# A second 4 MB place for the down weights in a mixture-of-experts loop, filled by DMA and copied by VectorE and ScalarE

### Which function is being tuned?

```python
def moe_ffn(h, w_router, b_router, w_gu, b_gu, w_down, b_down):
    ...
    logits = (hf @ w_router + b_router).astype(jnp.float32)
    top_vals, top_idx = lax.top_k(logits, TOP_K)          # TOP_K = 4
    gates = jax.nn.softmax(top_vals, axis=-1)
    ...
    def expert_block(args):
        xb, e = args                                      # e: one of 32 experts
        gu = xb @ w_gu[e] + b_gu[e]                       # 1024 x 2048
        gate = jnp.minimum(gu[:, :D_EXPERT], SWIGLU_LIMIT)
        up = jnp.clip(gu[:, D_EXPERT:], -SWIGLU_LIMIT, SWIGLU_LIMIT)
        glu = gate * jax.nn.sigmoid(SWIGLU_ALPHA * gate)
        return ((up + 1.0) * glu) @ w_down[e] + b_down[e] # 1024 x 1024
    ...
    ys = ys.astype(jnp.float32) * row_w[:, None]
    out = jax.ops.segment_sum(ys, row_tok, num_segments=T)
```

### Which lines change?

Four areas of 1 MB (`staged`) are laid into SBUF where the mixer's tiles and the expert's tiles lay; those tiles are moved or share a place (`hid` is `act_u`, `y_c` is `x_tok`, `hidT_c` is `act_gc`). The down weights of expert 0 still go straight to the ring. Those of every later expert are loaded into `staged`, the ones of expert 1 ahead of expert 0's own weights, and at the head of the expert's turn VectorE copies pieces 0 and 1 and ScalarE pieces 2 and 3 from `staged` to the ring. TensorE waits for the copies (`moved`) instead of the loads, and SyncE issues the staged loads of the expert after as the copies free the areas, behind the four gate and up pieces of the expert before that. The versions for over 160 tokens on VectorE and ScalarE, four rounds one after the other in the code, become loops.

```diff
+STAGE = HEAP - TT * 320 - 4 * UNIT
...
+        staged = [heap[:, STAGE + UNIT * j:STAGE + UNIT * (j + 1)] for j in range(4)]
...
+        stage_in = [signal(f"stage_in{j}", 16) for j in range(4)]
+        moved = {"dve": signal("moved_by_dve", 2), "act": signal("moved_by_act", 2)}
...
+            def load_staged(e, j):
+                sp.dma_start(staged[j], down_rows(e)[:, j // 2, j % 2, :]).then_inc(stage_in[j].sem, 16)
...
             exp_names = [name for name, _ in EXPERT]
+            last_of("s7")
+            for j in range(4):
+                load_staged(1, j)
             load_expert(0, after_mixer, exp_names[0:2] + exp_names[4:8] + exp_names[2:4])
-            with sp.Fori(0, NE - 1) as e:
-                load_expert(e + 1, after_expert(e), exp_names)
+            with sp.Fori(0, NE - 2) as e:
+                load_expert(e + 1, after_expert(e), exp_names[0:4])
+                for j in range(4):
+                    by = moved["dve" if j < 2 else "act"]
+                    sp.wait_ge(by.sem, by.at(j % 2 + 1, e + 1))
+                    load_staged(e + 2, j)
+            load_expert(NE - 1, after_expert(NE - 2), exp_names[0:4])
...
+            def down_arrived(e, j):
+                by = moved["dve" if j < 2 else "act"]
+                pe.wait_ge(by.sem, by.at(j % 2 + 1, e))
...
                     if r == 0 and k % 2 == 0:
-                        pe.wait_ge(exp_in[f"dn{k // 2}"].sem, exp_in[f"dn{k // 2}"].at(16, e))
+                        down_arrived(e, k // 2)
...
             def expert(e, rounds):
+                if rounds == R:
+                    with act.Fori(0, R) as r:
+                        single(e, r, 1)
+                    return
...
+            for j in (2, 3):
+                act.wait_ge(exp_in[f"dn{j}"].sem, 16)
+            f(router[:, 0, 62:63], router[:, 0, 60:61], ACT.Copy).then_inc(moved["act"].sem, 2)
             with act.Fori(0, NE) as e:
+                with act.If(e >= 1):
+                    for j in (2, 3):
+                        act.wait_ge(stage_in[j].sem, stage_in[j].at(0, e))
+                        f(piece(exp_stream, f"dn{j}", 1)[:, 0, :], staged[j], ACT.Copy).then_inc(moved["act"].sem, 1)
                 by_count(act, e, expert)
...
+            for j in (0, 1):
+                dve.wait_ge(exp_in[f"dn{j}"].sem, 16)
+            v.tensor_copy(router[:, 0, 61:62], gsum[:, 0, 0:1]).then_inc(moved["dve"].sem, 2)
             with dve.Fori(0, NE) as e:
+                with dve.If(e >= 1):
+                    for j in (0, 1):
+                        dve.wait_ge(stage_in[j].sem, stage_in[j].at(0, e))
+                        dve.wait_ge(dn_used.sem, dn_used.at(j + 1, e))
+                        v.tensor_copy(piece(exp_stream, f"dn{j}", 1)[:, 0, :], staged[j]).then_inc(moved["dve"].sem, 1)
                 by_count(dve, e, expert)
```

More of the change, by code:

```diff
@@ L53 @@
 GU = 4
+STAGE = HEAP - TT * 320 - 4 * UNIT
 SPLIT = 2 * DT * T + 4 * UNIT + 2 * FT * T
+BIAS = STAGE - 2 * 512 - 2 * FEW
 STOP = None
@@ L273, in build @@
         f_hi, f_lo = sb("f_hi", [P, FT, T], F32R), sb("f_lo", [P, FT, T], F32R)
-        sb("between", [P, 16384 - LRING])
+        sb("between", [P, RING + BIAS - LRING - SPLIT])
         bias_pair = sb("bias_pair", [P, 2, 512], F32R)
@@ L364, in build @@
         scale1, scale2 = take(8), take(8)
+        vtok = take(TT, P)
+        decay, decay2 = take(4), take(4)
+        small_done = take(1)
+        mod_rows = take(512)
+        w_rg = take(2 * 4, 64)
+        small = take(64)
+        stat = take(8, 2, NH)
+        attnT = take(4, T)
+        w_route = take(DT, NE)
+        b_down = take(D)[0:NE, :]
+        probs = take(NH, 384)
+        pT = take(2, 384)
+        assert take.areas[0][1] <= STAGE, take.areas
+        take = Carve()
+        take.areas[0][1:] = [STAGE, STAGE + 4 * UNIT]
         qT = take(4, T)
         kT = take(2, T)
-        vtok = take(TT, P)
         xr = take(4, 3 + T)
@@ L372, in build @@
         lru_t = take(4, T)
[L373 to L384, removed]
         xn = sq
@@ L390, in build @@
         sq_lru, sq_attn = lru_t, hT[:, 0:4, :]
-        sq_x1 = heap[:, 7500:7500 + DT * T].rearrange("p (a b) -> p a b", a=DT)
+        sq_x1 = flat_probs[:, 0:DT * T].rearrange("p (a b) -> p a b", a=DT)
         bias_cols = qT.rearrange("p a b -> p (a b)")[:, 0:512]
-        bias_raw = lru_a.rearrange("p a b -> p (a b)").rearrange("p (a b) -> p a b", a=2)
+        bias_raw = hT[:, 4:8, :].rearrange("p a b -> p (a b)").rearrange("p (a b) -> p a b", a=2)
         logits = attnT[0:NE, 0, :]
@@ L434, in build @@
         xgT = take_e(4, 2, FEW)
-        act_g, act_u, act_s = take_e(512), take_e(512), take_e(512)
-        hid, hidT, y_sb = take_e(512), take_e(512), take_e(512)
+        hidT, y_sb = take_e(512), take_e(512)
         sg_both = take_e(2 * T)
         sgT, sgC = sg_both[:, 0:T], sg_both[:, T:2 * T]
+        act_g, act_u, act_s = take_e(512), take_e(512), take_e(512)
         xgC = take_e(4, 2, FEWER)
-        act_gc, act_uc, act_sc, hid_c, hidT_c = take_e(T), take_e(T), take_e(T), take_e(T), take_e(T)
-        y_c = take_e(512)
+        act_gc, act_uc, act_sc = take_e(T), take_e(T), take_e(T)
+        hid, hid_c, hidT_c = act_u, act_uc, act_gc
+        y_c = x_tok
         pick, pickg = take_e(TT, T), take_e(TT, 2 * T)
         gateT = take_e(T)
-        expert_end = take_e.areas[0][1]
+        assert take_e.areas[0][1] <= BIAS, take_e.areas
+        staged = [heap[:, STAGE + UNIT * j:STAGE + UNIT * (j + 1)] for j in range(4)]
         router_at = HEAP - TT * 320
-        assert expert_end <= router_at, (expert_end, router_at)
         router = heap[:, router_at:HEAP].rearrange("p (a b) -> p a b", a=TT)
@@ L680, in _, with down_rows @@
                              bias_rows.rearrange("e (b f n) -> f e b n", b=2, f=2)[g % 2]).then_inc(bias_in.sem, 16)
+            def down_rows(e):
+                return dram["w_down"][e].rearrange("(f c p b) n -> p c f (b n)", f=2, c=2, b=2)
+            def load_staged(e, j):
+                sp.dma_start(staged[j], down_rows(e)[:, j // 2, j % 2, :]).then_inc(stage_in[j].sem, 16)
             def load_expert(e, free, names):
                 gu = dram["w_gu"][e].rearrange("(q p b) n -> p q (b n)", p=P, b=2)
-                dn = dram["w_down"][e].rearrange("(f c p b) n -> p c f (b n)", f=2, c=2, b=2)
+                dn = down_rows(e)
                 for name in names:
@@ L700, in free @@
                     j = int(name[2])
-                    if name.startswith("gu"):
-                        return (gu_used.sem, gu_used.at(j + 1, e)) if j < GU - 1 else (up_full.sem, up_full.at(R, e))
-                    return (dn_used.sem, dn_used.at(j + 1, e)) if j < 3 else (y_full.sem, y_full.at(R, e))
+                    return (gu_used.sem, gu_used.at(j + 1, e)) if j < GU - 1 else (up_full.sem, up_full.at(R, e))
                 return free
             exp_names = [name for name, _ in EXPERT]
+            last_of("s7")
+            for j in range(4):
+                load_staged(1, j)
             load_expert(0, after_mixer, exp_names[0:2] + exp_names[4:8] + exp_names[2:4])
-            with sp.Fori(0, NE - 1) as e:
-                load_expert(e + 1, after_expert(e), exp_names)
+            with sp.Fori(0, NE - 2) as e:
[5 more added lines that the diff above has]
+            load_expert(NE - 1, after_expert(NE - 2), exp_names[0:4])
             if stop == "moe":
@@ L1269, in double @@
                     if r == 0:
-                        pe.wait_ge(exp_in[f"dn{j}"].sem, exp_in[f"dn{j}"].at(16, e))
+                        down_arrived(e, j)
                     for k in (2 * j, 2 * j + 1):
@@ L1305, in _ @@
             for d in range(DT):
-                mm(acc[d], b_down[:, P * d:P * (d + 1)], gateT[0:NE, :], start=d % 2 == 0, stop=False,
-                   skip_group_check=True)
+                last = mm(acc[d], b_down[:, P * d:P * (d + 1)], gateT[0:NE, :], start=d % 2 == 0, stop=False,
+                          skip_group_check=True)
+            last.then_inc(dn_used.sem, 3)
             pe.wait_ge(slots_ready.sem, 2)
@@ L2321, in expert @@
             def expert(e, rounds):
[L2322 to L2326, removed]
+                if rounds == R:
+                    with dve.Fori(0, R - 1) as r:
+                        single(e, r, 1, False)
+                    single(e, R - 1, 1, True)
+                else:
+                    for r, at, u, pair in passes(rounds):
+                        if pair:
+                            double(e, at, u)
+                        else:
+                            single(e, at, u, at + u == R)
                 dve.wait_ge(sg_full.sem, sg_full.at(R, e))
```

### What did one profiled run look like?

How to read it: one execution, slowest core, us unless ns; L and a number is a source line. 1 busy time by engine, 2 the same in 40 slices (tenths; PEclk the granted TensorE clock), 3 DMA queues, 4 the chain that set the end, 5 groups by cost and what they waited for, 6 DMA issues and landing times.

```text
span 2084.7 us, 31267 instructions
## 1 busy us (share of the span) xinstructions
PE 2015.4 (97%) x12364; PEld 1316.7 (63%) x12365; DVE 905.9 (43%) x1591; ACT 641.8 (31%) x972; POOL 56.3 (3%) x65
## 2 busy tenths in 40 slices
PE   9999999989999999999999999999999999999999
PEld 6864333333333333333333599889999999799999
DVE  3522221212221122112212466876885549776874
ACT  1422110111111111111111335544654344635553
POOL 0000000000000000000000220000000020000000
PEclk9999999999999999999999999999999999999999
DMA  9786999479999999999999554324564644235553
GB/s 348 286 329 280 426 425 405 167 287 429 424 426 425 427 427 426 425 427 427 425 392 427 187 168 142 122 82 142 182 205 139 185 132 142 82 122 162 188 187 112
DMA packets 186467, 580.52 MB, mean 278 GB/s; under 512 B 21472, under 2 KB 138976, under 8 KB 150400
## 3 DMA queue, kind: packets, MB, share of 16 engines
q1 hardware_dynamic: 186368, 579.08, 71.7%
HBM read 577.74 MB, written 1.31 MB: 278 GB/s over the span
## 4 chain that ended last, share of the span: by engine, by line
PE 75%; DMA 17%; DVE 4%; ACT 3%; issue 1%; SPq 0%; ACTq 0%; DVEq 0%
DMA ring<-in_w_gu 16%; PE bank L1108 16%; PE bank L1116 7%; PE bank L817 4%; PE bank L1374 4%; PE bank L1375 3%; PE bank L1376 3%; PE bank L1607 3%; PE bank L1609 3%; PE bank L1608 3%; PE bank L898 2%; PE bank L1068 2%; PE bank L1054 2%; PE bank L1623 2%; PE bank L1625 1%; PE bank L1624 1%
## 5 line engine op out<-in xcount | busy, mean ns | idle before, releaser
L1108 PE MATMUL bank<-ring,heap 128*64 128x512 f32 x2112 | 473.9, 601 | 23.3 <-DMA ring<-in_w_gu 23.3
L1108 PEld LDWEIGHTS bank<-ring,heap 128*64 128x64 f32 x2112 | 146.4, 138 | 329.0 <-issue 282.0
L2262 DVE TENSOR_SCALAR heap<-bank 128x256 f32<-128x256 f32 x66 | 25.0, 420 | 681.5 <-PE bank L1108 681.5
L1116 PE MATMUL bank<-ring,heap 128*64 128x512 f32 x1120 | 249.5, 596 | 0.3 <-DVE heap L2319 0.3
L1760 ACT ACT_TABLE_LOAD x32 | 41.1, 1283 | 497.6 <-DVE heap L2262 497.6
L1374 PE MATMUL bank<-h_hi,w_hi 128*128 128x256 f32 x640 | 186.2, 291 | 1.2 <-DVE w_lo L2394 1.2
L2589 DVE TENSOR_TENSOR w_lo<-ring,w_hi 128x2048 fp32r<-128x2048 f32 (+1 forms) x64 | 142.4, 2226 | 98.8 <-ACT w_hi L1966 98.8
L1607 PE MATMUL bank<-h_hi,w_hi 128*128 128x256 f32 x640 | 181.7, 284 | 2.3 <-DVE w_lo L2589 2.3
L1375 PE MATMUL bank<-h_lo,w_hi 128*128 128x256 f32 x640 | 183.2, 286 | 0.0
L1376 PE MATMUL bank<-h_hi,w_lo 128*128 128x256 f32 x640 | 183.0, 286 | 0.0
L1608 PE MATMUL bank<-h_lo,w_hi 128*128 128x256 f32 x640 | 181.1, 283 | 0.0
(11 more groups left out here) (363 smaller groups left out, 3014.6 us busy)
## 6 DMA issues: line engine op xcount, KB each, us to landing
ring<-in_w_gu SPq DMA_DIRECT2D x128, 2048.0 KB, 19.6
ring<-in_w_down SPq DMA_DIRECT2D x128, 1024.0 KB, 18.1
ring<-in_ffn_w_up SPq DMA_DIRECT2D x44, 1024.0 KB, 7.6
ring<-in_w_in SPq DMA_DIRECT2D x32, 1024.0 KB, 8.1
ring<-in_w_ada SPq DMA_DIRECT2D x24, 1024.0 KB, 11.4
ring<-in_ffn_w_down SPq DMA_DIRECT2D x16, 1024.0 KB, 5.3
ring<-in_w_out SPq DMA_DIRECT2D x8, 1024.0 KB, 5.0
ring<-in_w_in SPq DMA_DIRECT2D x3, 2048.0 KB, 26.7
```

What stands on the lines that cost most here:

```text
L1108: last = mm(psum[g][both[f], :], gu_input(xgT, k), wt[:, g, f, :], start=False, stop=k == DT - 1, skip_group_check=True)
L1116: last = mm(psum[bank][FEW * f:FEW * f + n, :], x[:, o:o + n], wt[:, 512 * f:512 * (f + 1)], start=k == 0, stop=k == DT - 1)
```

### How long did it take before?

| what | value |
|---|---|
| time, median of 3 | 2083.56 us (2082.75 to 2085.18) |
| time of the profiled execution | 2086.45 us, span 2084.7 us |
| TensorE matmul busy | 2015.4 us, 97% of the span |
| VectorE busy | 905.9 us, 43% |
| ScalarE busy | 641.8 us, 31% |
| moved by DMA | 580.52 MB, mean 278 GB/s |
| chain of waits, share by engine | PE 75%, DMA 17%, DVE 4%, ACT 3%, issue 1% |

### Did it help?

The edit hardly moved the run time (+0.17%).

| | median | range | runs |
|---|---|---|---|
| before | 2084.52 us | 2081.68 to 2088.29 | 18 |
| after | 2088.53 us | 2082.94 to 2094.84 | 18 |

The ratio is 1.0017, with a 95% interval of 1.0011 to 1.0024: slower by 2.3 to 5.0 us. From the first expert's start to the last one's start it took 971.8 us in place of 966.7.

A forecast was written before the change was run, and what follows sets the result against it. In the expert loop TensorE (27.3 us per expert) and the loads (29.5 us) were taken as nearly level. Nearly nothing off the waits, hidden copies and 1 to 2 us of empty queue summed to plus 1 us: 2084.5 us, range 2074 to 2095.

The forecast's parts named there:

- The new place is for weights that nobody waits for: Expert loop: the extra 4 MB hold down weights, which TensorE never waits for; nearly nothing off 23.3 us of w_gu waits.
- A queue that is empty at the loop's start and behind the long expert: Load queue: staged loads issue about 4 us later, mostly hidden by some 15 us of queue; cost 1 to 2 us.
- The copies are hidden: Expert's head: two copies per engine, 1.86 us each, fit in 13.88 us before anything needs ScalarE; no cost.
- The sum, plus 1 us: Whole kernel: nearly nothing off the waits, copies hidden, 1 to 2 us at the queue; plus 1 us, 2084.5 us.
- The rival, that 4 MB of lead are worth 9.8 us: Expert loop: the 4 MB ahead become lead, 9.8 us out of 23.3 us of waits, 2074 us; chance of faster 0.22.

### Why was the prediction right on the side and short on the size?

The forecast was plus 1 us, 2084.5 us in a range of 2074 to 2095; measured were 2088.53 us after against 2084.52 before, slower by 2.3 to 5.0 us. The main cause of these is ScalarE's pair of copies at the expert's head. In the one expert of 32 that begins with a wide and a narrow round run together (up to 64 and up to 32 tokens; called the expert of two rounds) they stand in front of the gathered input, and lengthen that expert from 49.4 to 52.6 us. With the same four copies all on VectorE it takes 49.5 us and the kernel 1.0005 of before (0.9994 to 1.0016); with all four on ScalarE it takes 57.3 us and the kernel 1.0092. A second, smaller loss, 2.0 us, lies behind the long expert, the one of three rounds.

Point by point:

- **The new place is for weights that nobody waits for, so nothing comes off TensorE's 23.3 us of waits for gate and up weights.** Right. These waits went from 23.3 to 24.8 us, and the down product waited for no load before or after. The 4 MB loaded ahead of the loop stand for one expert's down weights. Behind them, each gate and up piece still has as many bytes in front of it, and its own place is freed by the same matmul. When one of four down pieces per expert was left out, 1.05 of 12.58 MB, those waits vanished and the kernel took 0.9873 of its time: the bytes set them. At about 426 GB/s, 12.58 MB take 29.5 us against 27.3 us of TensorE's work per expert, and a place in SBUF takes none of these bytes away.
- **A queue that is empty at the loop's start and behind the long expert loses 1 to 2 us.** Right, at the upper end. Behind the long expert the last staged load went out at about 469.8 in place of 465.1 us, the DMA share from 460 to 470 us fell from 1.00 to 0.81, and the stretch from the long expert's end to the expert of two rounds took 579.0 us in place of 577.0. At the loop's start the loss was 0.4 us.
- **The copies are hidden, since ScalarE is needed only after 13.88 us of gate and up product.** This step failed. It was read from experts of one round, where it holds. The version with two rounds asks ScalarE for a gathered input after one of its eight steps, and TensorE wants it after two: in the trace of before, the gather's matmuls start at 1014.44 us, 1.9 us of them, when the expert began at 1012.08. ScalarE had 3.63 us free there. The two copies alone, 3.71 us, would have fitted nearly; in front of them stood a table load of 1.28 us, for which the sum had no term. The wait went from 0.32 to 1.82 us, and the granted clock behind it to 0.71 of full for 5 us, where it had been 1.00; the two groups of matmuls behind the wait took 1.6 us longer in the chain (1.87 to 3.02 and 1.00 to 1.48 us). A wait longer by 1.5 us cost 3.2 us.
- **The sum, plus 1 us,** was therefore short mainly by that one term: 2.0 us at the queue and 3.2 us at this expert, 5.2 us by the stages of one execution each, with 3.5 us (2.3 to 5.0) measured over the whole kernel. That it stayed in the range all the same is in part luck: the input has one expert of 32 that begins this way, and it cost 3.2 us by itself. The loops in the version for over 160 tokens, alone, gave 1.0001 (0.9991 to 1.0012).
- **The rival, that 4 MB of lead are worth 9.8 us,** failed in both places. With the place given to the first two gate and up pieces I expected 9.8 us from it and found 1.5 us in the stretch behind the long expert, and a kernel at 1.0017: the next load then waits for the place of the third piece, and went out 14.0 us into the expert instead of 6.6, with 12.8 us of empty queue in that expert's first 20 us in place of 7.6. What lead is worth depends on when the next load may start, and not on the room alone.

On the table load: the Trainium skill, page "ScalarE activation tables: per-element evaluation and per-set limits", section "Table sets in the compiler and the runtime", says that the back end places the table loads per block. The trace agrees: the copies stand in a block of their own at the loop's head, and 31 loads of 1283 ns were added there, one for each of 31 experts.

### What carries over to other kernels?

More room ahead of a loop that is bound by its loads pays only if it takes bytes out from in front of the load that is waited for, or lets the queue start earlier; ask for each piece which matmul frees its place and which wait it ends. Work put at a loop's head costs nothing only if the tightest version of the body hides it, and not the commonest alone: look up the first use of that engine in each version. If the copies must be, give them to the engine that nobody asks for early; here VectorE did all four at 1.23 us each, and ScalarE took 1.90 us for one.

### What did the runs show of the hardware that was not expected?

A table load of 1.28 us stood in front of plain copies at the loop's head, and a second one, as before, in front of the gathered input's copy 5 us later, though no function other than a copy had run between them. Behind the wait of 1.8 us the granted clock in the next 5 us was 0.71, and the matmuls there lost about as much (1.6 us) as the wait itself had added (1.5 us).
